# A two-layer hybrid backbone on eight cores: norm steps, state scan and retention outputs in another order, the last projection moved into the MLP

### Which function is being tuned?

```python
hx = modulate(rmsnorm(x, norm_mix[l]), sh1, sc1)        # adaLN: sh, sc, g = silu(c) @ w_ada + b_ada
hc = modulate(rmsnorm(h, norm_mix[l]), csh1, csc1)      # context tokens
rq, rk, rv, rg, cq, ckv, kpe, u = split(hx @ w_in)      # 256 x4, 256, 128, 32, 256 columns
ret_l  = silu(rg) * head_norm(retention_bidir(rq, rk, rv, lg, fin_f, fin_b))   # chunks of 128, both directions
mla_l  = softmax(q_nope k_nope + q_pe k_pe) @ v          # 8 heads, keys: context and latent tokens
pool_l = windowed_mean(u) minus u, times w_pool          # windows of 2, 4, 8 and 16 tokens
x = x + g1 * (concat(ret_l, mla_l, pool_l) @ w_out)
x = x + g2 * (square(relu(modulate(rmsnorm(x, norm_mlp[l]), sh2, sc2) @ w_ff1)) @ w_ff2)
```

### Which lines change?

Ten edits, in the order of the program. (1) SyncE loads X's block 1 behind the arrival of the fourth adaLN weight, and the values' tables behind it; GpSimd waits for that block before the adaLN pieces 4 and 5; VectorE centres the pooling weights of layer 0 (`centre`) after the first block's norm parts. (2) In layer 1, squares, sums and parts of blocks 3 and 4 stand one block of k/vu later or earlier. (3) The loads of Wcq and Wlk change places, and the buffers with them. (4) The scan is 16 steps, spread over the kv steps of blocks 2 to 5 and the folding of the pooling weights; the pooling products of the first block stand ahead of the queries' down-projection. (5) Retention: the eight output products of a block stand in the next block's S, Q and o; K follows var; the gate's ScalarE and VectorE part is a step of its own, og, after three of the K. (6) In attention a piece of the adaLN vectors comes at every ninth tile rather than every fifth. (7) T and W of the last block are in `mlp_plan`, merged with the norm parts of the first block, W over the banks 0 to 6. (8) The MLP's steps turn over seven banks. (9) At the MLP's beginning and end squares, sums and parts of a block are placed anew: G in the iteration, E directly behind it, P (or F) in the iteration after. (10) Tally's end marker of attention goes.

```diff
...
         if b == 4:
-            main.append(("L", "cq"))
+            main.append(("L", "lk"))
         main += [("vu", b, tb) for tb in tiles_of(b)]
...
             nrm = ([("E", b + 1, "mix")] + norm_parts(b + 1, "mix") if b < 4 else []) + ([("G", b + 2, i, "mix") for i in range(4)] if b < 3 else [])
+        elif b == 0:
+            nrm = [("E", 3, "mix")] + norm_parts(3, "mix")
+        elif b == 1:
+            nrm = [("G", 4, i, "mix") for i in range(4)] + [("E", 4, "mix")]
         else:
-            nrm = [("G", 4, i, "mix") for i in range(4)] if b == 0 else [("E", 4, "mix")] + norm_parts(4, "mix") if b == 1 else []
+            nrm = norm_parts(4, "mix") if b == 2 else []
         out += merge(main, states(b - 1) if b else [], nrm)
...
             out.append(("A", 4 + b))
-    out += [("L", "lk"), ("L", "outp"), ("L", "ukv")]
+    out += [("L", "cq"), ("L", "outp"), ("L", "ukv")]
...
-    out += merge(shared(0) + shared(1) + shared(2), states(4) + [("scan",)])
-    out += shared(3) + shared(4) + shared(5) + [("wc", i, j) for i in range(2) for j in range(2)]
+    folded = [("wc", i, j) for i in range(2) for j in range(2)]
+    out += merge(shared(0) + shared(1), states(4))
+    out += merge(shared(2) + shared(3) + shared(4) + shared(5) + folded, [("scan", i) for i in range(1, NT - 1)])
+    def pool(b):
+        return [("pb", b, 0), ("pb", b, 1)]
+    def means(i):
+        return merge([("px", qblocks[i], oc) for oc in range(8)], pool(qblocks[i + 1]) if i + 1 < len(qblocks) else [])
+    out += pool(qblocks[0]) + means(0)
     for i in range(len(qblocks) + 1):
...
     out.append(("L", "qg"))
-    def pool(b):
-        return [("pb", b, 0), ("pb", b, 1)]
-    out += pool(qblocks[0])
-    for i, b in enumerate(qblocks):
-        nxt = pool(qblocks[i + 1]) if i + 1 < len(qblocks) else []
-        out += merge([("px", b, oc) for oc in range(8)], nxt)
+    for i in range(1, len(qblocks)):
+        out += means(i)
     out.append(("L", "outr"))
...
+    def gate(b):
+        return [("g", b, 0), ("g", b, 1)]
+    def ends(b):
+        return [("w", b, oc) for oc in range(8)]
     out += [("K", 0, h) for h in range(8)] if l == 1 else []
-    out += queries(qblocks[0]) + [("g", qblocks[0], 0), ("g", qblocks[0], 1)]
+    out += queries(qblocks[0]) + gate(qblocks[0]) + [("og", qblocks[0], 0), ("og", qblocks[0], 1)]
     for i, b in enumerate(qblocks):
         nxt = qblocks[i + 1] if i + 1 < len(qblocks) else None
-        scores = [("S", b, cp, par) for cp in range(len(tiles_of(b)) // 2) for par in range(2)]
-        out += merge(scores, queries(nxt) if nxt else [])
-        out += [("o", b, 0), ("o", b, 1)] + [("K", b, h) for h in range(8)] + [("var", b, 0), ("var", b, 1)]
+        prev = ends(qblocks[i - 1]) if i else []
+        S = [("S", b, cp, par) for cp in range(len(tiles_of(b)) // 2) for par in range(2)]
+        Q = queries(nxt) if nxt else []
         if nxt:
-            out += [("g", nxt, 0), ("g", nxt, 1)]
+            out += S[0:2] + [Q[0]] + S[2:3] + [Q[2]] + S[3:4] + [Q[1]] + prev[0:2] + [Q[3]] + prev[2:5]
+        else:
+            out += S + prev[0:5]
+        out += [("o", b, 0), ("o", b, 1)] + prev[5:8]
+        if nxt:
+            out += gate(nxt)
         else:
             out += [("L", "uq")] + [("Vt", kt) for kt in range(8)]
-        out += [("w", b, oc) for oc in range(8)]
-    out += [("L", "outm")] + [("Vt", kt) for kt in range(8, NT)]
+        out += [("var", b, 0), ("var", b, 1)]
+        out += [("K", b, h) for h in range(3)]
+        if nxt:
+            out += [("og", nxt, 0), ("og", nxt, 1)]
+        out += [("K", b, h) for h in range(3, 8)]
+    out += ends(qblocks[-1]) + [("L", "outm")] + [("Vt", kt) for kt in range(8, NT)]
     placed, r, late = [], 0, False
...
         late = late or s[0] == "c"
-        if s[0] in ("g", "o"):
-            placed.append((*s, (0 if s[0] == "g" else 2) + s[2]))
+        if s[0] in ("g", "o", "og"):
+            placed.append((*s, (2 if s[0] == "o" else 0) + s[2]))
         elif s[0] == "c":
...
             steps.append(side.pop(0))
-        elif pieces and c >= 16 and c % 5 == 0:
+        elif pieces and c >= 16 and c % 9 == 0:
             steps.append(pieces.pop(0))
...
         products(c)
-    steps += side + ahead
-    return units, tiles, steps
+    return units, tiles, steps + ahead
...
-    steps = norm_parts(blocks[0], "mlp")
+    last = blocks[-1]
+    steps = merge([("T", last, 0), ("T", last, 1)] + [("W", last, oc) for oc in range(6)], norm_parts(blocks[0], "mlp"))
     ada = [] if final else [("A", j) for j in range(12)]
...
         main = []
+        if it == 0:
+            main += [("W", last, 6), ("W", last, 7)]
         if it < len(jobs):
...
         if it + 2 < nb:
-            other += norm_sums(blocks[it + 2], "mlp")
+            other += [("G", blocks[it + 2], i, "mlp") for i in range(4)]
         if it >= nb and it % 2 == 0 and ada:
...
         done = it - 2 - 7 * nb
-        if done >= 0 and final:
-            other += norm_sums(blocks[done], "fin") + [("F", blocks[done], c) for c in range(8)]
-        elif done >= 0 and done < 4:
-            other += norm_sums(blocks[done], "mix") + norm_parts(blocks[done], "mix")
+        nm = "fin" if final else "mix"
+        if done >= 1:
+            other += [("F", blocks[done - 1], c) for c in range(8)] if final else norm_parts(blocks[done - 1], nm)
+        if done >= 0:
+            other += [("G", blocks[done], i, nm) for i in range(4)]
         steps += merge(main, other)
+        if it + 2 < nb:
+            steps.append(("E", blocks[it + 2], "mlp"))
+        if 0 <= done and (final or done < 3):
+            steps.append(("E", blocks[done], nm))
     if final:
-        steps += norm_sums(blocks[-1], "fin") + [("F", blocks[-1], c) for c in range(8)]
+        steps += [("F", blocks[-2], c) for c in range(8)] + norm_sums(blocks[-1], "fin") + [("F", blocks[-1], c) for c in range(8)]
     out, r = [], 0
     for s in steps:
-        if s[0] in ("f1", "f2", "E", "A"):
-            out.append((*s, r % 8))
+        if s[0] in ("f1", "f2", "E", "A", "W"):
+            out.append((*s, r % 7))
             r += 1
...
     Wvu = at(31232, "Wvu", [128, 8, 512], BF16)
-    Wcq = at(27136, "Wcq", [128, 8, 256], BF16)
-    Wlk = at(31232, "Wlk", [128, 8, 192], BF16)
-    Woutp = at(34304, "Woutp", [128, 2, 1024], BF16)
-    WpTf = at(38400, "WpTf", [128, 2, 128], F32)
+    Wcq = at(31232, "Wcq", [128, 8, 256], BF16)
+    Wlk = at(27136, "Wlk", [128, 8, 192], BF16)
+    Woutp = at(35328, "Woutp", [128, 2, 1024], BF16)
+    WpTf = at(30208, "WpTf", [128, 2, 128], F32)
     WpT = at(86400, "WpT", [128, 2, 128], BF16)
...
+        def projection(l, bi, oc, b):
+            n = BLK[bi][1]
+            if oc == 0:
+                e.wait_ge(*s.at("Woutm", l))
+            free(b)
+            if oc == 0:
+                e.wait_ge(*s.at("dve", ("T", l, bi, 1)))
+            for p in range(4):
+                o = mm(bank(b, 0, 128, 0, n), Wout_m[:, p, oc * 128:(oc + 1) * 128], mixA[:, p, 0:n], p == 0, p == 3)
+            o.then_inc(*s.up("pe", ("W", l, bi, oc)))
+            rel[b] = [("dve", ("W", l, bi, oc))]
...
-                if op in ("L", "scan", "A"):
+                if op in ("L", "scan", "A", "g"):
...
-                elif op == "g":
+                elif op == "og":
                     p = st[2]
...
+        def attended(l, bi, oc, b):
+            e.wait_ge(*s.at("pe", ("W", l, bi, oc)))
+            xup(e, l, 2, oc, bi, bank(b, 0, 128, 0, BLK[bi][1])).then_inc(*s.up("dve", ("W", l, bi, oc)))
...
                     part(("mix", l), st[1], st[2], tmpn)
+                    if l == 0 and st[1] == 0 and st[2] == 7:
+                        centre(0)
...
                 if op == "scan":
-                    for i in range(1, NT - 1):
-                        e.wait_ge(*s.own("dve"))
-                        for p in range(2):
-                            o = e.scalar_tensor_tensor(out=Ub[:, i, p * 64:(p + 1) * 64], in0=Ub[:, i - 1, p * 64:(p + 1) * 64], scalar=Gp[:, 1, p:p + 1],
-                                                       in1=Ub[:, i, p * 64:(p + 1) * 64], op0=ALU.mult, op1=ALU.add)
-                        o.then_inc(*s.up("dve", ("scan", l)))
-                    e.wait_ge(*s.at("Woutp", l))
-                    for i in range(2):
-                        o = ts(WpT[:, i, :], WpTf[:, i, :], psc[:, l, i:i + 1], ALU.mult)
-                    o.then_inc(*s.up("dve", ("WpT", l)))
+                    i = st[1]
+                    e.wait_ge(*s.own("dve"))
+                    for p in range(2):
+                        o = e.scalar_tensor_tensor(out=Ub[:, i, p * 64:(p + 1) * 64], in0=Ub[:, i - 1, p * 64:(p + 1) * 64], scalar=Gp[:, 1, p:p + 1],
+                                                   in1=Ub[:, i, p * 64:(p + 1) * 64], op0=ALU.mult, op1=ALU.add)
+                    o.then_inc(*s.up("dve", ("scan", l, i)))
+                    if i == 1:
```

(17 more changed lines are left out.)

70 lines of the change are left out of this document (33 added, 37 removed).

### What does the profiler show before the change?

One profiled execution on the slowest core, in us unless ns is written; L12 is line 12 of the kernel. 1 busy time (PEld: TensorE's weight loads), 2 busy tenths in 40 slices (PEclk: granted clock), 3 DMA queues, 4 the chain that ended last, 5 costly groups with the idle time before them and its releaser, 6 DMA issues.

```text
span 2563.0 us, 41057 instructions; the slowest of 8 cores (2552.0 to 2563.0 us)
## 1 busy us (share of the span) xinstructions
PE 2086.0 (81%) x14778; PEld 1021.0 (40%) x14778; DVE 1198.8 (47%) x2080; ACT 1123.7 (44%) x1386; POOL 160.2 (6%) x179
## 2 busy tenths in 40 slices
PE   0666876899975799998997768779998669999995
PEld 0232332555542355554543323235554224444442
DVE  2443655222214466664675645542222245665655
ACT  2533334789983411111235222459998441111122
POOL 1010122000000000000000101210000000000000
PEclk9888888999996899998998978889999789999997
DMA  9431203330032144445100212030000402323003
GB/s 175 133 54 34 34 17 60 52 50 2 2 56 45 23 66 67 66 66 83 17 9 0 53 43 42 9 60 2 2 2 1 83 1 34 50 33 50 1 1 131
DMA packets 85952, 109.41 MB, mean 43 GB/s; under 512 B 8128, under 2 KB 62912, under 8 KB 85504
## 3 DMA queue, kind: packets, MB, share of 16 engines
q0 software_dynamic: 67968, 71.05, 18.7%
q1 hardware_dynamic: 17792, 35.75, 4.4%
HBM read 169.18 MB, written 8.39 MB: 69 GB/s over the span
## 4 chain that ended last, share of the span: by engine, by line
PE 67%; ACT 12%; DVE 9%; issue 7%; DMA 5%; DVEq 0%; POOL 0%; ACTq 0%; POOLq 0%; SPq 0%
PE psS L485 44%; PE psT L485 11%; PE psO L485 7%; ACT PT L827 5%; PE psO L741 3%; ACT sqn L827 2%; DVE X L443 2%; DMA wadaA<-w_ada 2%; DVE t L1032 1%; DMA wadaC<-w_ada 1%; DVE tmp L1061 1%; ACT eg L827 1%; DMA rope<-ropeR 1%; DVE tmpn L1061 1%; DMA wadaB<-w_ada 1%
## 5 line engine op out<-in xcount | busy, mean ns | idle before, releaser
L827 ACT ACTIVATE PT<-psS 128x1536 bf16<-128x1536 f32 (+1 forms) x392 | 535.1, 1486 | 62.7 <-PE psS L485 60.0
L485 PE MATMUL psS<-H,W 128*128 128x512 bf16 (+1 forms) x1744 | 378.5, 374 | 20.3 <-ACT H L827 20.3
L485 PE MATMUL psS<-h,W 128*128 128x512 bf16 (+1 forms) x1728 | 375.6, 370 | 1.4 <-ACT rl L827 1.4
L443 DVE SCALAR_TENSOR_TENSOR X<-psS,modT,X 128x512 f32<-128x512 f32 (+1 forms) x506 | 353.0, 718 | 40.8 <-PE psS L485 18.7
L1032 DVE TENSOR_TENSOR h<-rl 128x512 bf16<-128x512 f32 (+1 forms) x288 | 190.4, 663 | 344.0 <-ACT rl L827 344.0
L485 PE MATMUL psS<-qTh,kTm 128*128 128x512 bf16 (+1 forms) x1168 | 320.8, 383 | 34.8 <-ACT PT L827 28.4
L827 ACT ACTIVATE rl<-psS 128x512 f32<-128x512 f32 (+1 forms) x218 | 124.3, 571 | 440.2 <-PE psS L485 434.4
L485 PEld LDWEIGHTS psS<-H,W 128*128 128x128 bf16 x1744 | 174.1, 100 | 214.8 <-issue 34.7
L485 PEld LDWEIGHTS psS<-h,W 128*128 128x128 bf16 x1728 | 169.7, 99 | 186.1 <-issue 5.7
L741 PEld LDWEIGHTS psO<-vaug,PT 128*128 128x128 bf16 x4640 | 192.1, 99 | 116.7 <-issue 47.2
L741 PE MATMUL psO<-vaug,PT 128*128 128x65 bf16 x4640 | 208.5, 195 | 16.2 <-DVE otok L1032 13.0
(11 more groups left out here) (282 smaller groups left out, 2182.7 us busy)
## 6 DMA issues: line engine op xcount, KB each, us to landing
W<-w_ff POOLq DMA_DIRECT2D x32, 1024.0 KB, 10.2
wadaB<-w_ada POOLq DMA_DIRECT2D x12, 1024.0 KB, 15.2
X<-xT SPq DMA_DIRECT2D x4, 2048.0 KB, 30.1
rope<-ropeR SPq DMA_DIRECT2D x16, 512.0 KB, 3.5
outT<-ost SPq DMA_DIRECT2D x32, 256.0 KB, 2.3
wadaC<-w_ada POOLq DMA_DIRECT2D x6, 1024.0 KB, 8.2
wadaA<-w_ada POOLq DMA_DIRECT2D x4, 1024.0 KB, 27.3
rope<-ropeP SPq DMA_DIRECT2D x8, 512.0 KB, 3.7
```

The costliest lines, as they stand in the source:

```text
L443: return e.scalar_tensor_tensor(out=X[:, oc, t0:t0 + n], in0=src, scalar=mod(l, gvi, oc, 1 if bi == 0 else 0), in1=X[:, oc, t0:t0 + n], op ...
L485: return e.matmul(out, lhsT, rhs, start=start, stop=stop)
L827: return e.activation(out=out, in_=in_, func=func, **kw)
```

### How fast was the old version?

| | us |
|---|---|
| median of 3 runs | 2566.9 (2563.33 to 2567.27) |
| profiled execution | 2564.58 |
| its span on the slowest core (core 3) | 2563.0 |
| spans of the eight cores | 2552.0 to 2563.0 |
| busy: TensorE / VectorE / ScalarE / GpSimd | 2086.0 (81%) / 1198.8 (47%) / 1123.7 (44%) / 160.2 (6%) |

### Faster or slower?

Run time went down by 4.3%.

The changed kernel takes 2456.2 us (median of four runs, from 2455.1 up) against 2567.0 us of the kernel before on the same chip: a ratio of 0.957, 95% interval 0.9551 to 0.9589. The profiled execution has a span of 2453.8 us on its slowest core, again core 3, where it was 2563.0: 109.2 us less. The forecast was 104 us less.

A forecast was written before the change was run, and what follows sets the result against it. TensorE was taken to bound the kernel, busy nearly throughout both MLPs, so gains lie at the seams. Terms 1 + 14 + 20 + 8 + 12 + 40 - 4 + 13 = 104 us gave a forecast of 2463 us, range 2430 to 2500.

The forecast's parts named there:

- Start: Loads at the kernel's start: reordering them behind the fourth adaLN weight gains 1 us, between -3 and +5.
- First weights: Start of the kv stage: loading Wlk in Wcq's place gains 7 us in each layer, 14 in all.
- kv stage: From Wlk to the queries: spread scan and moved pooling products gain 20 us, between +5 and +26.
- Retention: Retention blocks: moved outputs, gate and kT evictions gain 8 us, between -5 and +20.
- adaLN pieces: Layer 0's attention: pieces at every ninth tile gain 12 us, between +5 and +14.
- Projection in the MLP: Last block's outputs, moved into both MLPs' beginnings over seven banks: gain 40 us, between +25 and +44.
- End of layer 0's MLP: Waits for squares there grow from 18.9 to 22.9 us: -4 us, between -12 and +13.
- End of the kernel: Last MLP's end: the last sums come earlier, at 2536.2 for 2549.2, gaining 13 us, between +8 and +16.
- Layer 1's attention: Attention of layer 1: forecast 0, as the gain from adaLN pieces was for layer 0 alone.
- norm waits really go: Rival at the MLPs' norms: squares truly an iteration ahead of sums, 2446 us, or 2401 at both beginnings too; chance 0.11.
- The rival of retention: Retention: next scores wait for evictions and gates, the clock falls, costing 10 us instead of gaining 8, 2481; chance 0.12.
- The slower case: MLP iterations: turning seven banks makes TensorE wait or its clock fall, 2578 us if 1.6 us each; chance 0.03.

The follow-up runs named there:

- Experiment 6: Changed kernel with the keys' first rotary table loaded ahead of X's blocks 3 and 4: 2449.7 us for 2455.4, ratio 0.9537 to the kernel before.
- experiment 3: Changed kernel with the scan's 16 steps in one piece: Wlk to Wqg 105.9 us instead of 100.4 in layer 0, 100.7 instead of 92.3 in layer 1.
- experiment 4: Changed kernel with the first block's pooling products behind the queries' down-projection again: 2446.7 us by stages against 2446.8.
- experiment 5: Changed kernel with retention's order of before: retention took 6.9 us more in layer 0 and 5.7 us more in layer 1.
- experiment 2: Changed kernel with adaLN pieces at every fifth tile again: attention of layer 0 took 319.9 us instead of 303.7.
- Experiment 1: Changed kernel with the last block's transposes and output products back in attention on one bank: ratio 0.973 to the kernel before.
- experiments 7 and 8: Changed kernel with, in the MLPs, ScalarE's shift one part later (ratio to before 0.9538), or the four squares ahead of the norm parts (0.9445).
- experiment 10: Changed kernel with the MLP's steps turning over eight banks instead of seven: profiled execution 2456.3 us.

### Why was the prediction right, and where its steps were not?

The forecast of 104 us met 109, with its range, because the seams are mostly separate: what is won at one is not given back at the next, except at the start. Part of the closeness is luck. Against the stages some terms of the sum were too low by 13 us together and others too high by 8, and these cancel. Step by step:

- **Start** (+1): nothing was won by 96.60, near enough to the forecast. The bytes ahead of the rotary table are the same, and it landed 0.2 us from where it had. The Trainium skill's rule ("DMA: Bandwidth & Descriptors", "Issuing engines are not separate DMA queues"), by which the start gives 0, agrees with this trace. Experiment 6 shows that the order counts where it puts the table itself ahead of bytes that are not waited for yet.
- **First weights** (+14; 11.9): the waits for Wlk shrank by 6.6 and 5.3 us, to 2.38 and 2.35. The rest of the stages' 8.3 and 7.3 is something else, in layer 1 among it the 4.5 us named below under the end of layer 0's MLP.
- **kv stage** (+20; measured 16.5): the sum was near and its parts were not. The 5.9 us for the scan in layer 0 were near or too little (5.5 us and 8.4 in layer 1 by experiment 3, up to 10 by the stretch in experiment 4), and the 5.9 us for the pooling products should have been 0 by experiment 4. They cover no wait that counted.
- **Retention** (+8; measured 14.1 by the stages, 12 by experiment 5): the step that failed is "Of 3.8 won I keep 2.2 at full clock", taken over seven blocks. Latent block follows latent block as slowly as before, 30.34 for 30.42 us: the next block's K products wait 6.4 us for banks, as much as the waits that went (6.6). The prediction had named the bank as what is late next and sized it too low. What was won lies at both ends, at the context block and the last block, which I had as a remainder. So this term's sign was right for another reason than the one given.
- **adaLN pieces** (+12): 12.9 by the stage, 16 by experiment 2; some 2 us of the difference are what retention's new order costs in this stage (experiment 5). The products of a piece have two columns (128x2), not one.
- **Projection in the MLP** (+40): 38.1 to the first MLP products and 40.3 to the first sums (18.9 and 21.4), where the forecast counted 19.4 and 21.5. Experiment 1 gives 45 with the first iterations. VectorE set the pace from the third output on; for the first two it waited for TensorE (1.73 and 0.56 us), whose granted clock was 0.79 from 731 to 741.
- **End of layer 0's MLP** (-4): I had counted 5.6, 8.4, 8.2 and 0.7 of waits; they are 5.5, 8.3, 7.4 and 0, so 21.2 against the 18.9 of before. That costs 2.3, not 4. The stage lost 6.7, as 4.5 of the 18.9 (0.95 and 3.50 us, behind the first Wk product) belong to the next stage, where they were won. The chain of rounds and squares explains these waits, and experiments 7 and 8 show it: the one shortens the round, and 8.3 becomes 5.4 (core 0); the other takes the squares from behind it, and two of the three waits are gone. ("An iteration apart", which the prediction takes from a title, is meant of edit 9; this document's title does not have it.)
- **End of the kernel** (+13): sums at 2439.97, 13.8 us ahead of the end as forecast; the stage gained 16.2, of which 2.1 lie ahead of its first sums and belong to the projection.
- **Layer 1's attention** (0): 2.5 us came that no step of mine names; by experiment 5 1.8 of them belong to retention's order. The rest stays open.

Of the rivals, "norm waits really go" was no forecast of this change but of the next one: with squares first, the shift later and f2 ahead of f1, 67 us went from the two MLPs (40 and 27). The rival of retention fell in time (30.34 us from block to block, not more than 30.4), though the wait for banks that it names is there and the clock was 0.83 for 0.85. The slower case, the seventh bank, had no part: experiment 10 finds no difference, and in the middle of layer 1's MLP TensorE was busy in 370.00 of 370 us at 1.00, with seven banks and with eight. The Trainium skill ("TensorE: Matmul & The Clock Gate", "A second HAM failure mode: psum-queue depth-cycling") tells of a kernel whose cycling through banks left the engine briefly idle and made its clock swing. By that, taken as a rule, the clock would have fallen in each iteration; here the banks are cycled too, but the idle times are not there, and the clock did not fall.

### What carries over to other kernels?

Cost a reordering at its seams, each from the wait that stands on the bounding engine's timeline, and then ask of each what is late next: here this gave the sum within 5%, with some luck, and where the next wait was named but not counted out (the banks that the moved evictions and gates hold) the term failed. A busy time short of its window is worth a look as well: the 11 us missing in the middle of layer 0's MLP were one wait. When two engines hand work to and fro in program order, the round is the sum of their times, 2.75 us here; with one engine's instruction set one item later it was 1.72, what TensorE's products take. Count how many items stand in such a round: here four of eight. Work with no dependence, as squares are here, goes ahead of a chain and not behind it: 32 us here.

### What was not expected of the hardware?

An arrival time can be indifferent to the order ahead of it: with 5 MB moved behind the adaLN weights, those landed 9.7 us earlier, and the rotary table, last in line, at 95.54 for 95.32. So the last arrival of this stretch did not depend on the order ahead of it; the table came earlier only when it was itself put ahead of 4 MB (experiment 6). And with TensorE kept busy across a seam, the clock followed. The first 32 products of the MLP on 256 columns took 3.65 us in the changed kernel, at a granted clock of 1.00, behind outputs without waits at 0.79. In experiment 1 they took 4.97 us at 0.73, behind outputs with a wait of 1.00 us each and one of 6.47, in which the clock stood at 0.50, the lower level (745 to 759 us).
